# Turning a norm's rows two tiles ahead, rounded shifts in the joining, and narrow chunks between wide ones

### What is the reference?

```
# first block, each layer: wide projections of x, and narrow ones of 256 memory rows
h = rms_norm(x, norm_g) @ w_in
k, v = split(rms_norm(mem, mem_norm_g) @ w_mem_kv, 2)
# second block, each layer
proj = x @ w_in[l]                       # q, k, v, cb, cc, cu, qm, gates
kv = mem @ w_kv                          # 256 memory rows, 1024 columns
y_conv = cb * (3-tap causal conv of cc * cu)
x = layer_norm(ALPHA * x + merged @ w_out[l], ln1_g[l], ln1_b[l])
f = grouped_moe(x, w_router, ...)        # 16 experts, 2 for each token
x = layer_norm(ALPHA * x + f, ln2_g[l], ln2_b[l])
```

### Which lines change?

In the output product's norm tail the turns of tile 0 go between the last two product tiles, ScalarE takes the columns of a tile two tiles later, the turned tiles alternate between two pairs of PSUM banks, and all idle products but the last six are gone. In the joining the shift is loaded as eight rows, split into two rounded parts and added by four wide products a tile instead of eight exact ones with idle products before them; for the first two tiles the rows of the first kept expert are spread in the last expert's stage. In the projections the chunks on the memory are put between wide ones, the gated convolution runs beside the last chunk, and the idle products before the gate products are gone. The router has eight more idle products.

```diff
@@ projection, TensorE and VectorE
-                if beside and n >= beside[0]:
-                    dve.wait_ge(s.tile_taken, plan[n - 1].tile)
...
                     if beside and n >= beside[0]:
+                        dve.wait_ge(s.tile_taken, plan[beside[0]].tile)
                         next(work, None)
                         next(work, None)
...
                 if job["kind"] == "G":
-                    if plan[n - 1].job["kind"] != "G" and n < 6:
-                        idle_products(pe, m, 14, 4 * (n % 2))
@@ output_product, TensorE
+            def turn(t):
+                pe.wait_ge(s.finished, t + 1)
+                if t > 1:
+                    pe.wait_ge(s.taken, 2 * t - 2)
+                for half in range(2):
+                    for k in range(4):
+                        mm = pe.transpose(turned_half(t, half)[:, k, :], x[:, t, (4 * half + k) * P:(4 * half + k + 1) * P], m.ident[:, :])
+                    mm.then_inc(s.turned, 1)
...
                     for t in range(TT):
+                        if norm and q == len(steps) - 1 and t == TT - 1:
+                            turn(0)
                         for k in range(ks):
                             mm = product(t, k)
...
             if norm:
-                pe.wait_ge(s.added, TT + 1)
-                idle_products(pe, m, 8, 3)
-                for t in range(TT):
-                    if t + 1 < TT:
-                        pe.wait_ge(s.added, TT + t + 2)
-                        idle_products(pe, m, 6, 3)
-                    else:
-                        pe.wait_ge(s.rooted, TT)
-                        idle_products(pe, m, 6, 3)
-                    pe.wait_ge(s.finished, t + 1)
...
+                turn(1)
+                pe.wait_ge(m.router_loaded, norm.router.loaded)
+                logits(0)
+                turn(2)
+                logits(1)
+                logits(2)
+                pe.wait_ge(s.rooted, TT)
+                idle_products(pe, m, 6, 6)
+                turn(3)
+                logits(3)
@@ output_product, ScalarE
                 for t in range(TT):
                     square_rows(act, s, t_, x, t)
-                    if t:
-                        take_columns(t - 1)
+                    if t > 1:
+                        take_columns(t - 2)
                     take_root(act, s, t_, t)
+                take_columns(TT - 2)
                 take_columns(TT - 1)
@@ hawk_layer, projection
-                    conv=((1, 1), (2, 0), (2, 1), (4, 0)), gates=(3, 5, 7, 10), scan=((6, 1), (8, 1), (11, 1), "last"),
+                    conv=((1, 1), (2, 0), (2, 1), (4, 0)), gates=(3, 6, 9, 11), scan=((5, 1), (8, 1), (10, 1), "last"),
...
-                    job("za", 1, 512, "T", take_T(lruT, ACT.Silu)), gates(0),
-                    job("za", 1, 512, "T", take_T(lruT, ACT.Silu, first=4), 512), gates(1),
-                    job("zb", 1, 512, "T", take_T(restT, ACT.Silu)), gates(2), mem_k, mem_v, gates(3), mem_q,
+                    job("za", 1, 512, "T", take_T(lruT, ACT.Silu)), gates(0), mem_k,
+                    job("za", 1, 512, "T", take_T(lruT, ACT.Silu, first=4), 512), gates(1), mem_v,
+                    job("zb", 1, 512, "T", take_T(restT, ACT.Silu)), gates(2), mem_q, gates(3),
@@ nsa_layer, projection: keys, vs, q, mem_k, mem_v, mem_q, z, zm becomes
+  keys, vs, mem_k, q, mem_v, z, mem_q, zm
@@ route, TensorE
-        idle_products(pe, m, 12, 5)
+        idle_products(pe, m, 20, 5)
@@ route_and_run_experts, TensorE
                 turn_h(s.h_turned)
+                if b == LAST:
+                    pe.wait_ge(s.tail_taken, N_EXPERTS - KEPT)
+                    pe.wait_ge(s.out_taken, 2 * KEPT)
+                    spread_rows(pe, m, kept, 0, 0)
...
                     down(p, room[b, p], s.used)
+            spread_rows(pe, m, kept, 1, 0)
@@ combine_and_norm
             def spread(t):
-                for n, row in enumerate(kept.rows):
-                    for half in range(2):
-                        mm = pe.matmul(m.ps[:, (2 * t + half) * BANK:(2 * t + half + 1) * BANK], kept.by_row[:, n, t * P:(t + 1) * P],
-                                       row[:, half * 512:(half + 1) * 512], start=n == 0, stop=n == len(kept.rows) - 1)
+                for n in range(1 if t < kept.ahead else 0, len(kept.rows)):
+                    mm = spread_rows(pe, m, kept, t, n)
                 mm.then_inc(s.spread, 1)
 
             def shifts(t):
                 pe.wait_ge(s.added, 2 * t + 2)
-                idle_products(pe, m, 4, 2 * t)
-                for k in range(DK):
-                    pe.matmul(region(DK * t + k), t_.b[:, k * P:(k + 1) * P], m.ident[:, :], start=k % 4 == 0, stop=False)
+                for half in range(2):
+                    for part in (shift_hi, shift_lo):
+                        pe.matmul(m.ps[:, (2 * t + half) * BANK:(2 * t + half + 1) * BANK], as_r(part[:, :]),
+                                  as_r(flat(picks[:, 4 * half:4 * half + 4, :])), start=part is shift_hi, stop=False)
...
             open_norm(dve, s, t_)
+            if xT:
+                dve.tensor_copy(as_r(picks[:, :, :]), m.ident[0:DK, 0:DK].unsqueeze(2).broadcast_to([DK, DK, P])).then_inc(s.shift_split, 1)
+                dve.wait_ge(s.shift_loaded, 16)
+                dve.tensor_copy(as_r(shift_hi[:, :]), shift[:, :]).then_inc(s.shift_rounded, 1)
...
@@ second_layer, first projection
                 job("cb", 1, 512, "T", take_T(cb)),
+                mem_k,
                 job("cc", 1, 512, "T", take_T(cc)),
+                mem_v,
                 job("cu", 1, 512, "T", take_T(cu)),
                 job("qm", 1, 512, "T", take_T(qmT, scale=MEM2_HD ** -0.5)),
-            ] + memory_kv(memT, a["w_mem_kv_2"][layer], 512, kmT, vm), ahead=True,
-                beside=(4, lambda dve, step: gated_conv(dve, step, cb, cc, cu, z, m.col["conv_w_2"][:, 12 * layer:12 * layer + 12], ybT[1])))
+            ], ahead=True,
+                beside=(5, lambda dve, step: gated_conv(dve, step, cb, cc, cu, z, m.col["conv_w_2"][:, 12 * layer:12 * layer + 12], ybT[1])))
```

More of the change, by code:

```diff
@@ L589, in output_product, with turned_half @@
         hi = sb("y_hi", [P, K, SEQ])
+        def turned_half(t, half):
+            at = ((0, 1), (3, 4))[t % 2][half] * BANK
+            return m.ps[:, at:at + BANK].rearrange("p (k n) -> p k n", k=4)
         @block.sync
@@ L613, in _, with logits @@
         def _(pe):
+            def turn(t):
[6 more added lines that the diff above has]
+                    mm.then_inc(s.turned, 1)
+            def logits(t):
+                for half in range(2):
+                    pe.wait_ge(s.taken, 2 * t + half + 1)
+                    for k in range(4 * half, 4 * half + 4):
+                        pe.matmul(m.ps[0:N_EXPERTS, LOGIT_BANK * BANK + t * P:LOGIT_BANK * BANK + (t + 1) * P], norm.router.w[:, k, :],
+                                  norm.columns[:, k, t * P:(t + 1) * P], start=k == 0, stop=k == DK - 1)
             idle_products(pe, m, 4)
@@ L642, in _ @@
             if norm:
-                pe.wait_ge(s.added, TT + 1)
-                idle_products(pe, m, 8, 3)
-                for t in range(TT):
-                    if t + 1 < TT:
-                        pe.wait_ge(s.added, TT + t + 2)
-                        idle_products(pe, m, 6, 3)
-                    else:
-                        pe.wait_ge(s.rooted, TT)
-                        idle_products(pe, m, 6, 3)
-                    pe.wait_ge(s.finished, t + 1)
-                    if t:
-                        pe.wait_ge(s.taken, 2 * t)
-                    for half in range(2):
[L656 to L666, removed]
+                turn(1)
[8 more added lines that the diff above has]
+                logits(3)
         @block.scalar
@@ L688, in take_columns @@
                         act.wait_ge(s.turned, 2 * t + half + 1)
-                        act.activation(norm.columns[:, 4 * half:4 * half + 4, t * P:(t + 1) * P],
-                                       m.ps[:, half * BANK:(half + 1) * BANK].rearrange("p (k n) -> p k n", k=4), ACT.Copy).then_inc(s.taken, 1)
+                        act.activation(norm.columns[:, 4 * half:4 * half + 4, t * P:(t + 1) * P], turned_half(t, half), ACT.Copy).then_inc(s.taken, 1)
                 for t in range(TT):
                     square_rows(act, s, t_, x, t)
-                    if t:
-                        take_columns(t - 1)
+                    if t > 1:
+                        take_columns(t - 2)
                     take_root(act, s, t_, t)
+                take_columns(TT - 2)
                 take_columns(TT - 1)
@@ L1347, in hawk_layer @@
                 rider, gates = lru_rider(sb2, m, a, xa, lruT, bag(
-                    conv=((1, 1), (2, 0), (2, 1), (4, 0)), gates=(3, 5, 7, 10), scan=((6, 1), (8, 1), (11, 1), "last"),
-                    taken=(16, 24, 32, 40)))
```

(36 more changed lines are left out.)

### What does the profiler show before the change?

One profiled execution on the slowest core, in us unless ns is written; L12 is line 12 of the kernel. 1 busy time (PEld: TensorE's weight loads), 2 busy tenths in 40 slices (PEclk: granted clock), 3 DMA queues, 4 the chain that ended last, 5 costly groups with the idle time before them and its releaser, 6 DMA issues. The chain is left out here.

```text
span 3237.0 us, 36139 instructions
## 1 busy us (share of the span) xinstructions
PE 3038.0 (94%) x14020; PEld 2402.7 (74%) x14020; DVE 1898.8 (59%) x2845; ACT 1137.5 (35%) x1969; POOL 338.9 (10%) x476
## 2 busy tenths in 40 slices
PE   7979999889999899999999899999999999989997
PEld 6758877677876676776787678877677678767885
DVE  5462345353566545755644688853575564568887
ACT  3441132321444112143002577731214300156774
POOL 0020021000442001210000200010121000011001
PEclk9989999999999999999999999999999999999999
DMA  3222212223801232202234599933220222458995
GB/s 126 65 66 91 91 35 69 70 92 95 335 1 56 76 103 70 78 27 66 91 91 183 230 372 405 379 103 104 69 79 26 65 91 91 181 237 330 406 406 196
DMA packets 153970, 465.21 MB, mean 144 GB/s; under 512 B 15662, under 2 KB 33225, under 8 KB 128457
## 3 DMA queue, kind: packets, MB, share of 16 engines
q1 hardware_dynamic: 145016, 430.93, 37.2%
q0 software_dynamic: 8784, 31.99, 2.6%
HBM read 413.07 MB, written 49.81 MB: 143 GB/s over the span
## 5 line engine op out<-in xcount | busy, mean ns | idle before, releaser
L167 DVE CAST weights_r<-weights 128x1024 fp32r<-128x1024 f32 (+4 forms) x248 | 205.8, 830 | 722.3 <-DMA weights<-in_w_in 291.2
L154 PE MATMUL ps<-x_cols_hi_r,weights_r 128*128 128x512 f32 x896 | 359.9, 402 | 3.3 <-DVE weights_r L352 1.9
L169 DVE TENSOR_TENSOR weights_r<-weights,weights_r 128x1024 fp32r<-128x1024 f32 (+4 forms) x248 | 353.5, 1425 | 8.5
L156 PE MATMUL ps<-x_cols_hi_r,weights_r 128*128 128x512 f32 x896 | 356.0, 397 | 0.0
L155 PE MATMUL ps<-x_cols_lo_r,weights_r 128*128 128x512 f32 x896 | 355.7, 397 | 0.0
L1085 POOL TENSOR_SCALAR weights<-weights,weight 128x256 f32<-128x256 f32 (+3 forms) x304 | 151.7, 519 | 689.9 <-DVE weight L979 426.3
L1029 ACT ACTIVATE weights<-weights,minus_top 128x256 f32<-128x256 f32 (+3 forms) x304 | 166.8, 550 | 116.1 <-DVE minus_top L942 115.9
L154 PEld LDWEIGHTS ps<-x_cols_hi_r,weights_r 128*128 128x128 f32 x896 | 169.5, 189 | 49.3 <-issue 4.6
L155 PEld LDWEIGHTS ps<-x_cols_lo_r,weights_r 128*128 128x128 f32 x896 | 169.6, 189 | 41.7 <-issue 1.4
L156 PEld LDWEIGHTS ps<-x_cols_hi_r,weights_r 128*128 128x128 f32 x896 | 169.3, 189 | 41.1
L154 PE MATMUL ps<-hawk_xT_hi_r,weights_r 128*128 128x512 f32 x384 | 155.8, 406 | 3.5 <-DVE weights_r L169 2.8
(11 more groups left out here) (572 smaller groups left out, 6949.5 us busy)
## 6 DMA issues: line engine op xcount, KB each, us to landing
weights<-in_w_in SPq DMA_DIRECT2D x60, 1024.0 KB, 5.4
weights<-in_hawk_w_in SPq DMA_DIRECT2D x27, 1024.0 KB, 5.2
x_cols_hi<-in_w_exp_gate SPq DMA_DIRECT2D x22, 1024.0 KB, 7.4
x_cols_lo<-in_w_exp_up SPq DMA_DIRECT2D x18, 1024.0 KB, 8.8
attn_T<-in_w_exp_down SPq DMA_DIRECT2D x18, 1024.0 KB, 8.3
weights<-in_w_exp_down SPq DMA_DIRECT2D x16, 1024.0 KB, 8.2
block_x<-expert_x_rows SPq DMA_DIRECT2D x31, 512.0 KB, 8.8
expert_y_rows<-block_y POOLq DMA_DIRECT2D x29, 512.0 KB, 8.2
```

The source lines that it names most:

```text
L154: pe.matmul(out, as_r(left[1]), as_r(right[0]), start=start, stop=False)
L156: return pe.matmul(out, as_r(left[0]), as_r(right[0]), start=False, stop=stop)
L167: dve.tensor_copy(as_r(hi), lo).then_inc(rounded, 1)
L169: dve.tensor_tensor(as_r(lo), lo, as_r(hi).bitcast(F32), ALU.subtract).then_inc(done, 1)
```

### What were the times without the change?

| | |
|---|---|
| time, median of 3 | 3241.21 us (3235.77 to 3246.17) |
| the profiled execution | 3238.75 us, span 3237.0 us |
| TensorE (PE) busy | 3038.0 us, 94% |
| VectorE (DVE) busy | 1898.8 us, 59% |
| ScalarE (ACT) busy | 1137.5 us, 35% |
| granted TensorE clock, mean | 0.976 |

### Faster or slower?

The edit hardly moved the run time (-0.23%).

The kernel with the change takes 3234.07 us (median of 20 executions), the one before 3243.23 us beside it: the ratio is 0.9977, 95% interval 0.9968 to 0.9985, or 7.5 us (4.9 to 10.4) less. The forecast was 30 us. The two medians alone differ by 9.2 us; where a gain stands with an interval here, it is worked out from the ratio.

What follows compares the result with a forecast made beforehand. TensorE was taken to bound the kernel nearly everywhere (94% busy). Norm tail 12, joining 7, projections 6 and fillers 5 us sum to 30 us, 3241 to 3211 us, 8 in 10 between 3195 and 3228.

Steps and rivals of the forecast that it cites:

- the one on the projections: Projections: 6 us of split-weight waits back in the first two layers, plus 5 us from fillers removed ahead of the gates.
- the two fillers taken out: Projections, ahead of the gates: two fillers of 28 records, 3.29 us each, removed; 5 us of 6.6 gained.
- a narrow half can hide nothing whichever chunk follows it: Second block's first projection, 6.6 us of split-weight waits: narrow half too short for next load and split; no gain expected.
- the norm tail: Output product's norm tail: VectorE's 5.34 us wait for the root and 0.7 us of smaller waits go; 6 us twice, 12 us.
- The joining: Joining: VectorE's 2.63 us and smaller waits and last turn's shifts go, 5 us; spread moved, 1 us a layer; 7 us.
- the way named for a slower end: Tails without filler: lower granted clock, following products at half speed, moved splits waiting longer; 3255 us, chance of slower 0.03.

### Why was the prediction wrong?

The kernel became 7.5 us faster where 30 were forecast. The main cause is that two of the change's three parts hardly paid. Alone, the joining made the kernel 10.7 us faster, the tail 3.2 us, and the changes in the projections made it 5.5 us slower; these add to 8.4 us faster, within the interval of the whole (4.9 to 10.4). The new order in the projections made new waits for weights, 17.41 us in the first layer instead of 11.00, and what the tails gained was in part given back in the experts' first blocks, which ended 3.5 and 4.3 us later after the router's start.

The step that failed most is the one on the projections: 6 us back from memory chunks between wide ones, and 5 us from the two fillers taken out, 11 us in all. Measured were 5.5 us the other way (2.6 to 8.8). The fillers were sized rightly for their stage: with them alone out, the first layer's projection went from 186.62 to 180.60 us. The order is what was wrong: with it, the same stage takes 188.46. A half of a 256-column memory chunk keeps TensorE for 3.4 us. In the old order another memory chunk or gate products came next, and there were two waits of note in the first layer, 8.17 and 2.83 us; in the new order a wide half comes next, whose load and split took 9.1 us at the first of them, and there are five waits, 17.41 us. Behind the two long ones at the memory chunks the wide chunk begins at a granted clock of 0.50 to 0.63. The forecast said that a narrow half can hide nothing whichever chunk follows it, but applied that to the second block alone, where the waits did stay (6.6 us before, 6.9 after); in the first layer it counted the 8.17 us as removable and not the new waits.

The second failed step is the norm tail: 12 us from two tails. The mechanism was right: VectorE's 5.34 us wait for the root is gone, and with the tail changed alone the two stages became 4.9 and 5.1 us shorter. The forecast stopped at the tail's end. Behind it the first expert block has to turn the next block's rows, which come through a scatter to memory and a load, and arrive 36 to 37 us after the start of the router, the stage behind the tail, in every trace with that scatter: 36.24 and 36.52 us before, 37.38 and 37.31 after. In the changed kernel TensorE was at the block's first product 20.8 us after the router's start, where it had been 23.0 and 23.7, and so stood 3.61 and 5.06 us for those rows, where it had stood 1.84 and 1.45; then its clock was at the lower level (0.50 in the 4 us behind the wait in the fourth layer, 1.00 before). The block ended 48.56 and 49.61 us after the router's start instead of 45.06 and 45.35, so of the 3.7 and 6.6 us by which the tails were shorter there, 3.5 and 4.3 were given back. When the rows lay ready, the tail's change was worth 13.7 us by the medians; with the scatter in place, 4.8 (3.2 by the ratio, 8.8 faster to 1.9 slower). That the wait and the clock behind it are the whole of this difference is argued: in the execution traced with ready rows TensorE was not early, at 23.8 us.

The joining was right: 7 us were forecast, its two stages became 5.7 and 1.7 us shorter, and alone it was worth 10.7 us (6.8 to 14.3). Not foreseen were a new wait of 2.29 us for the norm's rows, which now come later than the adds, and a slower last turn (3.58 us, 1.95 before).

The range, 3195 to 3228, failed with the two steps. Of the way named for a slower end, one half came true: the moved splits waited longer, 48.1 us in all instead of 40.4. The other half, a lower granted clock in the tails without fillers, came elsewhere: in both norm tails the clock stayed at 1.00, but it was lower behind the new waits, and in the joining's last turn, whose fillers are gone (0.53).

What is not settled: why the joining's timed gain is above what its rows account for; how the loss in the projections divides between the waits, the clock and the gated convolution's new place; why TensorE is early behind the router in some executions and not in others; and the 2 to 4 us by which the expert stages of unchanged kernels differ from one execution to another.

### What carries over to other kernels?

Before narrow chunks are put between wide ones, compare a narrow half's products (here 3.4 us) with the load and split of the half that follows: with a wide one behind each (here 9.1 us) there was a wait behind each here, and a lower clock after it. A stage that ends sooner is not yet a gain: follow the change to the first waits behind the stage, and ask what sets them and what the clock does behind them. Change the parts one by one on the chip where a change has several: here the best part alone was as fast as the whole.

### What did the runs show of the hardware?

Short waits cost more than their length. In the first layer's projection after, waits of 4.55 and 4.27 us were followed by wide chunks of 24.0 and 24.9 us (113.40 to 137.41 and 152.94 to 177.80), where the same chunks took 22.8 us in the old order (103.34 to 126.14 and 132.30 to 155.09). In the first joining a wait of 1.86 us, where fillers and shift products had kept TensorE at work, was followed by a turn at a granted clock of 0.53.

VectorE stood behind GpSimd: its subtraction of 0.69 us took 2.75 while GpSimd multiplied from 102.50 to 105.17 us. The Trainium skill, SBUF — State Buffer, section Who interferes with whom, says that a VectorE instruction with two inputs in SBUF contends with a GpSimd instruction that reads SBUF; this row agrees. One other subtraction of this size in the same trace ran beside GpSimd for over 2 us, and took 2.78; the 54 that did not took 0.69.

How early TensorE comes to an expert block can hang on its clock. The products that pick the first block's rows took 7.13 us at a granted clock of 1.00 in both layers of the changed kernel, and 8.87 and 9.98 us at 0.80 and 0.71 before; the time was then spent waiting for the next block's rows. That the eight more fillers ahead of them are the reason is not shown: with the tail changed alone, which has the same fillers, these products took 7.13 us in the fourth layer but 10.09 us, at 0.70, in the third.
